# A two-layer hybrid SSD, RWKV-7 and attention step: the query, key and RWKV key norms, the attention's value read-out, the low-rank products and the modulation groups change place

**Trace summary.** How to read it: one execution, slowest core, us unless ns; L and a number is a source line. 1 busy time by engine, 2 the same in 40 slices (tenths; PEclk the granted TensorE clock), 3 DMA queues, 4 the chain that set the end, 5 groups by cost and what they waited for, 6 DMA issues and landing times.

```text
span 1951.0 us, 30919 instructions
## 1 busy us (share of the span) xinstructions
PE 1637.2 (84%) x11861; PEld 1380.7 (71%) x11861; DVE 934.4 (48%) x1754; ACT 533.2 (27%) x922; POOL 38.0 (2%) x33
## 2 busy tenths in 40 slices
PE   4799884759998979999877998655899987999995
PEld 2599543348986479999827984332888944999995
DVE  1452455577665354422415427356766746353223
ACT  0333333442431121111104342335333302211102
POOL 0000000000000010000000000000000000100000
PEclk8799995769999989999987999858899998999997
DMA  7533450110001219999551344302000012599950
GB/s 232 165 109 108 141 168 6 45 42 2 6 2 32 87 44 291 295 297 296 154 178 44 98 130 153 106 1 87 1 2 6 2 31 87 161 295 298 290 188 33
DMA packets 193530, 229.69 MB, mean 118 GB/s; under 512 B 15320, under 2 KB 179040, under 8 KB 193248
## 3 DMA queue, kind: packets, MB, share of 16 engines
q1 hardware_dynamic: 191872, 221.79, 35.8%
q0 software_dynamic: 1072, 2.88, 0.5%
q10 hardware_dynamic: 432, 2.96, 0.4%
HBM read 224.72 MB, written 2.88 MB: 117 GB/s over the span
## 4 chain that ended last, share of the span: by engine, by line
PE 74%; DVE 15%; ACT 6%; issue 4%; SPq 1%; POOLq 0%; DMA 0%; ACTq 0%; DVEq 0%; POOL 0%
PE ps L623 61%; PE ps L627 4%; ACT ar_a L1768 4%; PE ps L629 4%; PE ps L628 4%; PE ps L635 1%; ACT ar_b_r L1768 1%; DVE ar_a L1506 1%; DVE ar_a L1439 1%; DVE ar_a L1473 1%; DVE ar_a L1438 1%; DVE h_t L1496 1%; DVE h_t L1508 1%; DVE ar_a L1507 1%; DVE sml L1487 1%
## 5 line engine op out<-in xcount | busy, mean ns | idle before, releaser
L623 PE MATMUL ps<-h_t,ring 128*128 128x128 f32 x2688 | 306.9, 275 | 5.1 <-ACT h_t L1768 5.1
L623 PEld LDWEIGHTS ps<-h_t,ring 128*128 128x128 f32 x2688 | 303.4, 192 | 5.5 <-issue 5.5
L623 PE MATMUL ps<-y_t,ring 128*128 128x128 f32 (+1 forms) x1600 | 243.0, 311 | 10.4 <-DVEq L1213 10.4
L623 PEld LDWEIGHTS ps<-y_t,ring 128*128 128x128 f32 x1600 | 203.4, 193 | 46.7 <-issue 14.7
L1768 ACT ACTIVATE ar_a<-ps 128x384 f32<-128x384 f32 (+4 forms) x178 | 85.3, 479 | 499.7 <-PE ps L623 418.7
L623 PE MATMUL ps<-ring,scond 128*2 128x256 f32 x768 | 180.8, 396 | 31.5 <-issue 12.6
L623 PEld LDWEIGHTS ps<-ring,scond 128*2 128x2 f32 x768 | 65.5, 88 | 138.6 <-issue 47.9
L1768 ACT ACTIVATE h_t<-ps 128x384 f32<-128x384 f32 (+1 forms) x180 | 89.2, 495 | 183.4 <-PE ps L623 183.1
L623 PE MATMUL ps<-h_t,ar_a 128*128 128x128 f32 x1152 | 138.4, 276 | 0.0
L1711 DVE TENSOR_TENSOR ar_a<-ps,ar_a 128x256 f32<-128x256 f32 x42 | 17.8, 424 | 246.8 <-ACT ar_a L1768 246.8
L623 PEld LDWEIGHTS ps<-h_t,ar_a 128*128 128x128 f32 x1152 | 133.1, 192 | 0.7
(11 more groups left out here) (292 smaller groups left out, 2229.3 us busy)
## 6 DMA issues: line engine op xcount, KB each, us to landing
ring<-in_moe_w SPq DMA_DIRECT2D x126, 1024.0 KB, 5.5
ring<-in_ada_w SPq DMA_DIRECT2D x48, 1024.0 KB, 5.3
ring<-in_w_in SPq DMA_DIRECT2D x24, 1024.0 KB, 5.6
ring<-in_w_out SPq DMA_DIRECT2D x8, 1024.0 KB, 5.0
cst<-shape_constants ACTq DMA_DIRECT2D x1, 1991.0 KB, 9.7
out<-ar_a POOLq DMA_DIRECT2D x3, 512.0 KB, 3.0
ar_a<-in_x_sample SPq DMA_DIRECT2D x1, 1024.0 KB
ring<-in_w_in SPq DMA_DIRECT2D x2, 512.0 KB, 4.0
```

Source lines behind the costliest of these rows:

```text
L623: return pe.matmul(out, lhsT, rhs, start=start, stop=stop)
```

**Timings so far.**

- time, median of 3 runs: 1952.34 us (1952.21 to 1952.95)
- time of the profiled execution: 1952.69 us
- its span in the trace: 1951.0 us
- mean granted TensorE clock: 0.900 of full speed
- PE, DVE, ACT busy: 1637.2, 934.4, 533.2 us
- instructions in the trace: 30919

**Computes.**

```python
mod = (silu(cond) @ ada_w + ada_b)                 # 6 x 1024 modulation values per layer
# A) SSD heads: chunks ("tiles") of 128 tokens, decay matrices, local states
y = rmsnorm(y_ssd * silu(z), ssd_norm_g)
# C) differential attention
q, k = rope_2d(rmsnorm(q)), rope_2d(rmsnorm(k))
wgt = softmax(q0 k0) - lam * softmax(q1 k1);  o = rmsnorm(wgt @ v)
# B) RWKV-7, both directions d
kk = k * rwkv_kk;  kk = kk * rsqrt(max(sum(kk * kk), 1e-24))
wl = w0[d] + tanh(xw) @ w2[d]                      # low-rank product for the decay
a  = sigmoid(a0[d] + xa @ a2[d])                   # low-rank product for the key gate
decay = exp(-exp(-softplus(-wl) - 0.5));  kd = k * (1 + (a - 1) * rwkv_ka)
```

**Patch.**

1. **Query and key norms among the SSD tiles.** The squares are taken by ACT in the input projection's loop (into a part of `ar_b`). PE's four `qn` products stand behind the first decay rows, ACT's four pairs of Ln and Exp ahead of its copies of `xtr`, DVE's four multiplications ahead of the weighting of x. `rot0`, `rot1` and `kout` stand between the local states 1 and 2, and DVE's six rotary operations there too. The SSD norm `sn` moves behind the scores of unit 0.
2. **Modulation groups spread.** ada(4) stands where ada(5) stood, ada(5) to ada(7) in the tile loop. Groups 8 and 9 are cut into halves by the new `ada_half`: one half per unit in attention units 0 to 3, between scores(u + 1) and the transposes of u. ada(10) and ada(11) follow the low-rank products; the turn of group 11 follows `LT`, and DVE reads it, and forms the second norm's gain, after `unit_lower(0)`.
3. **Values a unit later.** DVE's order becomes weights(u), values_out(u - 1), score_max(u + 1).
4. **RWKV key norm inside attention.** ACT scales the key and squares it at u = 0, PE's three `kn` products and DVE's three maxima stand at u = 1, ACT's Ln and Exp at u = 3, DVE's multiplication at u = 4; they use parts of `y_t` and `vtok` as buffers. The second scaling, kxa, is at u = 2.
5. **Low-rank products in one go.** Twelve products, first w of both directions, then a; twelve sigmoids in a row, one load of the table of exponentials. A second set of buffers lets DVE do decay_sums(0), decay_sums(1), keys(0), factors(0), keys(1), factors(1). f_rho moves from POOL to DVE. PE starts `LT` of each direction when its factors are there; the transposes of v follow those of `bt` and `kt`.

```diff
@@ -166,37 +166,36 @@
+    jobs += [(f"xtr{t}", "a") for t in range(TT)] + ada(4)
+    jobs += [("lst0", "v"), ("lst1", "v"), ("rot0", "v"), ("rot1", "v"), ("kout", "a"), ("lst2", "v")] + cb(0)
...
+        sig2, aa2 = (sig, three(y_t, 1)), (aa, vtok)
+        dd2, dx2, en2, ep2 = (dd, f_be[1]), (dx, f_al[1]), (en, f_rho[1]), (ep, f_ka[1])
...
-                for d in range(2):
-                    g.wait_ge(S["decay_exp"], 4 * d + 4)
-                    g.tensor_tensor(f_rho[d][:, :, :], rkv[:, 0:3, :], en[:, :, :], ALU.mult).then_inc(S["rho_ready"], 1)
...
+                def ada_half(q, half, b):
+                    k = 2 * q + half + (0 if q < ADA_EARLY else N_INS)
+                    arrived(k)
+                    for c in range(KD):
+                        i = mm(b[0:2, 256 * half:256 * half + 256], scond[:, c, :], slot8(k)[:, c, :], c == 0, c == KD - 1)
+                    if half == 0:
+                        used(i)
+                    else:
+                        full(i)
+                        pe.wait_ge(S["bank_full"], table[f"ar{q}"].n + 1)
+                        pe.sem_inc(ring_free, 1)
...
                 decay_rows(0)
-                ada(4)
+                pe.wait_ge(S["qk_sq"], 1)
+                for c in range(4):
+                    b = claim(f"qn{c}")
+                    full(mm(b[:, 0:NT], cc(C_B32), sq_qk[:, c, :]))
...
-                ada(5)
...
+                ada(4)
+                local_state(0)
+                local_state(1)
+                pe.wait_ge(S["qk_rs"], 4)
+                for q in range(2):
+                    b = claim(f"rot{q}")
+                    for o in range(2):
+                        i = mm(b[:, 256 * o:256 * o + 256], cc(C_ROT), qk[:, 2 * q + o, P:NT])
                     full(i)
+                local_state(2)
...
-                    ada(6 + t)
+                    ada(5 + t)
...
-                ada(9)
-                b = claim("sn")
...
+                pe.wait_ge(S["qk_ready"], 2)
                 scores(0, 0)
+                b = claim("sn")
...
                 for u in range(2 * TT):
                     if u + 1 < 2 * TT:
                         scores((u + 1) // 2, (u + 1) % 2)
+                    if u in (0, 2):
+                        q = 8 + u // 2
+                        full(ada_turn(q - 1, claim(f"at{q - 1}"), 0))
+                        arb = claim(f"ar{q}")
+                        ada_half(q, 0, arb)
+                    if u in (1, 3):
+                        ada_half(8 + u // 2, 1, arb)
+                    if u == 1:
+                        pe.wait_ge(S["kk_sq"], 1)
+                        for j in range(NJ):
+                            b = claim(f"kn{j}")
+                            full(mm(b[:, 0:NT], cc(C_B64), sq_kk[:, j, :]))
                     weighted_values(u // 2, u % 2)
...
-                pe.wait_ge(S["kk_sq"], 1)
-                for j in range(NJ):
...
+                for n, r in (("w", slice(0, 64)), ("a", slice(64, 128))):
+                    for d in range(2):
+                        for j in range(NJ):
+                            b = claim(f"l{n}{d}{j}")
+                            full(mm(b[:, 0:NT], lo[r, d, P * j:P * j + P], xwa[r, :]))
+                ada(10)
+                ada(11)
...
-                pe.wait_ge(S["f_ready"], 2)
                 for d in range(2):
+                    pe.wait_ge(S["f_ready"], d + 1)
                     row_halves("LT", 0, d, f_be, f_al)
-                pe.wait_ge(S["rho_ready"], 2)
+                ada(12)
...
+                    if s == 0:
+                        for t in range(TT):
+                            b = claim(f"vt{t}")
...
-                ada_later(4)
+                for c in range(4):
+                    v.wait_ge(S["qk_sq"], c + 2)
+                    do(STT(out=qk[:, c, :], in0=qk[:, c, :], scalar=col("qn" if c < 2 else "kn"), in1=rs_qk[:, c, :],
+                           op0=ALU.mult, op1=ALU.mult), "qk_rs")
...
-                    local_out(t)
+                local_out(1)
+                for q in range(2):
+                    b = filled(f"rot{q}")
...
+                    do(TTT(tmp, bv, sb_, ALU.mult), "emptied_v")
+                    do(TTT(qv, qv, cb_, ALU.mult))
+                    do(TTT(qv, qv, tmp, ALU.add), "qk_ready")
+                local_out(2)
...
-                    ada_later(5 + t)
+                    ada_later(4 + t)
...
                 for u in range(2 * TT):
                     weights(u)
+                    if u > 0:
+                        values_out(u - 1)
                     if u + 1 < 2 * TT:
                         score_max(u + 1)
-                    values_out(u)
+                    if u in (0, 2):
+                        ada_later(7 + u // 2)
+                    if u == 1:
+                        for j in range(NJ):
+                            b = filled(f"kn{j}")
+                            do(TS(rs_kk[:, j, :], b[:, 0:NT], 1e-24, None, ALU.max), "emptied_v")
+                        tell("kk_max")
+                    if u == 4:
+                        v.wait_ge(S["kk_rs"], 1)
+                        do(TTT(kkn[:, :, :], kkn[:, :, :], rs_kk[:, :, :], ALU.mult))
+                values_out(2 * TT - 1)
...
+                def decay_sums(d):
+                    v.wait_ge(S["lora_ready"], 3 * d + 3)
                     for j in range(NJ):
+                        do(v.tensor_tensor_scan(dd2[d][:, j, :], cc(C_SCAN, NT), sig2[d][:, j, :], 0.0, ALU.mult, ALU.add))
...
-                    ada_later(9 + d)
+                    do(TTT(ddt, ddt, bc3(mref2[d], 9, P), ALU.subtract))
+                    do(TTT(dx2[d][:, :, :], dd2[d][:, :, :], sig2[d][:, :, :], ALU.subtract), "decay_pre")
...
+                def keys(d):
...
+                def factors(d):
                     v.wait_ge(S["decay_exp"], 4 * d + 4)
+                    do(v.tensor_copy(fin[d].rearrange("p j t -> p (j t)"), tile3(en2[d])[:, :, 127 if d == 0 else 0]))
+                    do(TTT(f_be[d][:, :, :], aa2[d][:, :, :], ep2[d][:, :, :], ALU.mult))
+                    do(TTT(f_al[d][:, :, :], kkn[:, :, :], dx2[d][:, :, :], ALU.mult), "f_ready")
+                    do(TTT(f_ka[d][:, :, :], sig2[d][:, :, :], ep2[d][:, :, :], ALU.mult))
+                    do(TTT(f_rho[d][:, :, :], rkv[:, 0:3, :], en2[d][:, :, :], ALU.mult), "rho_ready")
+                decay_sums(0)
+                decay_sums(1)
+                ada_later(9)
+                keys(0)
+                factors(0)
+                keys(1)
+                ada_later(10)
+                factors(1)
...
                 unit_lower(0)
+                ada_later(11)
+                norm_gain(8, SC2, "n2")
...
+                    if n == N_INS - 3:
+                        do(act(sq_qk, qk, ACT.Square), "qk_sq")
...
+                decay_rows(0)
+                for c in range(4):
+                    b = filled(f"qn{c}")
+                    do(act(rs_qk[:, c, :], b[:, 0:NT], ACT.Ln, bias=eps), "emptied_a")
+                    do(act(rs_qk[:, c, :], rs_qk[:, c, :], ACT.Exp, scale=-0.5), "qk_sq")
...
+                decay_tiles(0)
+                ada_copy(4)
+                b = filled("kout")
+                do(act(stg[:, 768:1024], b[:, 0:256], ACT.Copy), "emptied_a")
+                tell("stage_kv")
...
+                b = filled("sn")
+                do(act(rs[:, :], b[:, 0:NT], ACT.Ln, scale=1.0 / 384, bias=eps), "emptied_a")
+                do(act(rs[:, :], rs[:, :], ACT.Exp, scale=-0.5), "sn_rs")
...
+                    if u == 0:
+                        for j in range(NJ):
+                            do(act(kkn[:, j, :], rkv[:, 3 + j, :], ACT.Copy, scale=col("kk", j)))
+                        do(act(sq_kk[:, :, :], kkn[:, :, :], ACT.Square), "kk_sq")
...
+                    if u == 2:
+                        for j in range(NJ):
...
+                    if u == 3:
+                        a.wait_ge(S["kk_max"], 1)
+                        do(act(rs_kk[:, :, :], rs_kk[:, :, :], ACT.Ln, scale=65536.0))
+                        do(act(rs_kk[:, :, :], rs_kk[:, :, :], ACT.Exp, scale=-0.5, bias=cst[:, C_KKB:C_KKB + 1]), "kk_rs")
+                    if u in (1, 3):
+                        ada_copy(8 + u // 2)
...
+                for n, dst, bias in (("w", sig2, "w0"), ("a", aa2, "a0")):
+                    for d in range(2):
+                        for j in range(NJ):
+                            b = filled(f"l{n}{d}{j}")
+                            do(act(dst[d][:, j, :], b[:, 0:NT], ACT.Sigmoid, bias=col(bias, 3 * d + j)), "emptied_a")
+                            tell("lora_ready")
+                exp_ln_tables()
                 for d in range(2):
-                    if d == 1:
-                        a.wait_ge(S["f_ready"], 1)
-                        a.wait_ge(S["rho_ready"], 1)
...
+                    if s == 0:
+                        a.wait_ge(S["f_ready"], 2)
+                        for t in range(TT):
```

230 lines of the change are left out of this document (74 added, 156 removed).

**Forecast.** The prediction took chains from engine to engine to bound the touched stretches. Its terms, -1.7 - 27.8 + 5.8 - 18.8 + 3.9, made -38.6 a layer, -77.2 in two; from 1952.69 that gave 1875.5 us, range 1857 to 1902.

**Outcome.** The edit saved 4.2% of the run time.

The changed kernel takes **1870.0 us** (median of 4 runs, 1869.5 to 1871.1) against 1952.3 of the kernel before: ratio 0.9581, interval 0.9564 to 0.9598. The forecast was 1875.5, range 1857 to 1902. The profiled execution took 1870.35 us, its span 1868.7, at a mean clock of 0.926.

A forecast was written before the change was run, and what follows sets the result against it.

The forecast's parts named there:

- SSD tiles: SSD tiles: with the norm in front, DVE's work fits its window and ends at 238.6 instead of 240.3, -1.7 a layer.
- this bound (8.75 instead of 7.07): SSD tiles: if the remaining PE modulation group takes 8.75 instead of 7.07, the tiles gain 0.
- To the scores: Last SSD tile to first scores: ada(9), SSD norm, query and key chain and rotation leave, -27.8 a layer.
- Attention: Attention: takes in four half groups, `sn` and `kn`, lasting 59.8 against 54.0, +5.8 a layer.
- here PE's groups, not DVE, set the unit: Attention: PE's groups set a unit's length, 10.5 with a half group and 7.1 for the first without.
- the rivals' full and half clock: Attention: PE at 2.4 GHz, -0.3, total 1863, chance 0.16; or at 1.2 GHz, +14.7, total 1893, chance 0.15.
- 4.4: Attention: length taken for one half group on PE, half of the 8.75 of a group that followed idle PE.
- Last values to the end of the factors: Output norm unchanged, 0; RWKV factors fall from 65.0 to 46.2, -18.8 a layer.
- the price of that choice: RWKV factors: small copy taken at 0.17 without POOL beside it; if it stays 2.47, 4.6 come back per layer.
- the chain did vanish: Rival: norm chain does not fit the tiles' front and returns ahead of the scores, 18.1 a layer, 1912, chance 0.07.
- Ahead of the levels: End of unit_lower to first level: 72 products come behind unit_lower, 7.4 instead of 3.5, +3.9 a layer, bounds +1 and +6.
- the slower case: Rival, RWKV levels: PE stays at half clock after waiting; 1995 with 60 lost in each layer, chance 0.04.

The follow-up runs named there:

- e1: Changed kernel with only the query and key norm and rotation put back between the last SSD tile and the scores: 1895.7 us.
- e2: Changed kernel with modulation groups 8 and 9 taken out of attention and put whole ahead of unit 0's scores: 1895.3 us.
- e5: Changed kernel with the RWKV key norm put back behind attention, the scaled keys staying in attention: 1874.7 us.
- e3: Changed kernel with DVE reading out the values in the same unit again: 1880.6 us.
- e7: Changed kernel with each half group (and the RWKV key's products) between a unit's transposes and its products with the values: 1869.6 us.
- e10: As e7, and ACT also copies a unit's transposes ahead of the next unit's exponentials: 1859.1 us.
- e12: Kernel before, with one edit: ACT copies a unit's transposes ahead of the next unit's exponentials: 1931.5 us.
- e4: Changed kernel with the first direction's f_rho on POOL again, placed beside DVE's small copy: 1876.4 us in a single run.
- e13: Changed kernel with DVE and ACT doing the RWKV directions one after the other, as if with one set of buffers: 1875.7 us.
- e6: Changed kernel with other PSUM banks ahead of the RWKV levels, and DVE reading the last modulation group ahead of unit_lower: 1855.9 us.

**Why the prediction was right, and where it was not.**

A layer gains 40.1 between the first `csr` product and the first product of the levels, where the sum of the forecast was 38.6; the start of that stretch is 0.5 earlier, so the squares in the input projection cost nothing that shows. That the sum is so near is in part luck: the tiles came out 1.4 worse, and attention, the factors and the place ahead of the levels 0.6, 0.8 and 1.4 better. In the order of its steps:

**SSD tiles, -1.7 forecast, -0.27 measured.** DVE's part came as worked out: scaling ends at 219.69 (219.8 forecast) and the last step ahead of the exponentials at 238.62 (238.6). But PE, with one group less, was then idle for 7.08, and the group behind it took 9.72, its window at a clock of 0.72. The step named this bound (8.75 instead of 7.07) and took the better end.

**To the scores, -27.8 forecast, -27.95 measured.** The chain of norm and rotation vanished from here. e1 shows its price in the front, 6.9: what left the front (a group) and what came in about cancelled.

**Attention, +5.8 forecast, +5.2 measured: the size is right by luck, and the mechanism wrong but for one unit.** The step that failed is "here PE's groups, not DVE, set the unit". It holds in unit 1 alone, where PE goes from the half (4.29) to the key's products (2.17) and the transposes with gaps of at most 0.30, and ACT waits 1.74 for it; the transposes end at 296.83, where 296.8 was forecast:

```profile
289.85 4.29 PE L624 MATMUL ps<-ring,scond 128*2 128x256 f32 x16
...
294.44 2.17 PE L624 MATMUL ps<-y_t,cst 128*128 128x384 f32 x6 [0.30 <-PE ps L624]
...
296.45 0.38 PE L636 MATMUL ps<-cst,ar_a 128*128 128x128 f32 x2
...
296.82 0.59 ACT L1801 ACTIVATE ar_a<-ps 128x128 f32<-128x128 f32 x2 [1.74 <-PE ps L636]
```

In units 2 and 3 PE has done its half and the transposes, and waits 3.77 and 2.40 for ACT's copies. Read-outs were 11.2, 8.5, 11.4, 8.6 and 3.5 apart, not 10.5 with halves and 7.1 without. Taken out one at a time, the halves cost 5.2 at most (e2), the key norm's steps 6.1 (e5), and the later read-out gives back 6.1 (e3). That these come to 5.2 together is chance: they are not terms of one sum, and the SSD norm and the key's two scalings (1.91 each on ACT), which also came into attention, were not taken out. The forecast let the key's small steps "push a copy by at most 0.7" and gave the read-out no weight.

What sets units 2 to 4 is a loop through ACT: PE's scores, DVE's maxima, ACT's four exponentials, behind them ACT's copies of the former unit's transposes, PE's values, and only then PE's next scores. Anything that ACT does between exponentials and copies (1.91 for `kxa` in the unit shown, 1.16 + 1.26 for the key) is in the loop; a half on PE runs beside it. In the kernel before, the same queue of ACT is closed by DVE instead: its read-out waits for the values, its weights follow, and only then its maxima, 1.36 after the scores have ended (331.44):

```profile
329.92 0.29 DVE L1444 COPY ar_a<-ps 128x128 f32<-128x128 f32 x1 [3.84 <-PE ps L623]
...
330.34 1.10 PE L860 MATMUL ps<-ar_b 32*128 32x256 f32 x8
...
332.80 0.56 DVE L1425 TENSOR_REDUCE sml<-ps 128x1 f32<-128x384 f32 x1
```

With the later read-out DVE's last two sets of maxima wait for the scores instead (1.28 each), which fits what e3 gives back. e2 spoke against the groups, e7 against PE's order alone as the cure. e10 and e12, which move the copies to the front of ACT's queue (e10 on top of e7), give 4.5 and 10.3 a layer: that the copies stood in the loop is shown, on both kernels.

On the clock, the row is 0.83 over attention, between the rivals' full and half clock: the halves took 3.62, 4.29, 3.61 and 4.50 where 4.4 was taken. In e7, where a half came after PE had stood idle (5.20, ahead of a transpose), it took 6.38 (timeline, then its window):

```profile
281.69 0.47 PE L637 MATMUL ps<-cst,ar_a 128*128 128x128 f32 x1 [5.20 <-DVE ar_a L1452]
...
283.38 6.38 PE L625 MATMUL ps<-ring,scond 128*2 128x256 f32 x16
```

```profile
283.38:289.76 6.38, 6.38 (x19) 1.89 (x20) 2.69 (x11) 2.04 (x10) 0.00 (x0) 0.56 0.00 0
```

The Trainium skill, "TensorE: Matmul & The Clock Gate", section "Part 1: The HAM clock gate", has activity release the throttle; the trace agrees in direction, 0.50 in the kernel before, 0.83 with the halves, and 0.65 without them in e2.

**Last values to the end of the factors, -18.8 forecast, -19.6 measured.** The output norm is 0.5 shorter at a clock of 1.00. From DVE's last multiplication (337.39) to the scan are 3.52 (3.95 forecast), 5.97 for each direction's sums (5.95), and the small copy is 0.17; e4 brings back 2.47 with POOL beside it, as the price of that choice had it. The change's order of the directions carries little of the 19.6: e13 gives back 3.4. The key norm's place carries 8.0 (e5), f_rho of one direction 0.9 (e4); what is left was not taken apart.

**Ahead of the levels, +3.9 forecast, +2.47 measured.** The 72 products did come behind `unit_lower`, in 5.81 instead of 7.2; the value lies below the bounds of the products, inside those of the step. The cause is the one that the step named: with other banks (e6) the loss is gone.

**The rivals.** Neither level of the clock came alone; the chain did vanish; the levels ran at 0.97, so the slower case has no support.

**What to carry to other kernels.**

In a loop that passes through several engines, write down each engine's queue of one turn and look for work of the next turn that stands ahead of work of this one: moving two copies was worth 0.6% here on the new kernel and 1.0% on the old. An engine that becomes busier is not thereby the bound; take the added work out again, and see whether the stage shrinks by as much. Where products come late, look at which bank they wait for before looking at the data.
